# Mixture-of-experts items of 64 tokens instead of 32, two column tiles wide instead of four

## The diff under test

SLOTS, the tokens of an item, goes from 32 to 64. Gate/up now fills two banks (gate in bank 0, linear half in bank 1), two column tiles of 64 in each; gather and down use two column tiles as well, and each column tile of down takes all eight chunks. The activations lie on all 128 partitions, so that the four elementwise steps read 128 x 512 values instead of 64 x 512; the buffer's unused half need not be zeroed any more. The number of items per expert is worked out in the kernel from the counts of tokens: one for up to 64. The ring and the loads are as before.

```diff
-SLOTS = 32
-TILES = P // SLOTS
-XCOLS = D // TILES
+SLOTS = 64
...
-        act_pad = wo_mid[:, 0:512]
+        act, sig = wo_mid[:, 0:512], wo_mid[:, 512:1024]
...
                 for tt in range(TT):
-                    for b in range(TILES):
-                        last = pe.matmul(bank[3][SLOTS * b:SLOTS * (b + 1), 0:XCOLS], pick[:, tt, :],
-                                         h[:, tt, XCOLS * b:XCOLS * (b + 1)],
-                                         start=(tt == 0), stop=(tt == TT - 1))
+                    for b in range(2):
+                        last = pe.matmul(bank[3][SLOTS * b:SLOTS * (b + 1), :], pick[:, tt, :],
+                                         h[:, tt, 512 * b:512 * (b + 1)], start=(tt == 0), stop=(tt == TT - 1))
...
-                for c in range(XCOLS // P):
+                for c in range(4):
                     last = pe.transpose(bank[3][:, c * P:(c + 1) * P], xg[:, c * P:(c + 1) * P], ident[:, :])
...
-                        for q in range(TILES):
-                            o = part * 2 * D_FF + 512 * q
-                            last = pe.matmul(bank[0][SLOTS * q:SLOTS * (q + 1), :], xgT[:, c % 2, c // 2, :],
-                                             piece(PIECES_E * step + k)[:, o:o + 512],
-                                             start=(c == 0), stop=(c == KC - 1))
+                        for b in range(2):
+                            for j in range(2):
+                                o = part * 2 * D_FF + D_FF * b + 512 * j
+                                last = pe.matmul(bank[b][64 * j:64 * j + 64, :], xgT[:, c % 4, c // 4, :],
+                                                 piece(PIECES_E * step + k)[:, o:o + 512],
+                                                 start=(c == 0), stop=(c == KC - 1))
...
                         for j in range(2):
-                            r = 64 * j + SLOTS * (f % 2)
-                            last = pe.matmul(bank[2][r:r + SLOTS, :], actT[:, f % 4, SLOTS * (f // 4):SLOTS * (f // 4 + 1)],
+                            last = pe.matmul(bank[2][64 * j:64 * j + 64, :], actT[:, f % 4, 64 * (f // 4):64 * (f // 4 + 1)],
                                              piece(PIECES_E * step + GU_PIECES)[:, f * D + 512 * j:f * D + 512 * j + 512],
-                                             start=(f == 1), stop=(f >= KC - 2))
+                                             start=False, stop=(f == KC - 1))
...
-            v.memset(act_pad[2 * SLOTS:P, :], 0.0)
...
-                v.tensor_scalar(glu, bank[0][0:2 * SLOTS, :], SW_LIMIT, None, ALU.min).then_inc(glu_sb, 1)
-                v.tensor_scalar(lin, bank[0][2 * SLOTS:P, :], SW_LIMIT, -SW_LIMIT, ALU.min, ALU.max).then_inc(moe_v, 1)
+                v.tensor_scalar(glu, bank[0][:, :], SW_LIMIT, None, ALU.min).then_inc(glu_sb, 1)
+                v.tensor_scalar(lin, bank[1][:, :], SW_LIMIT, -SW_LIMIT, ALU.min, ALU.max).then_inc(moe_v, 1)
```

More of the change, by code:

```diff
@@ L318, in build @@
         at[0] = 2048
[L319 to L322, removed]
-        act_pad = wo_mid[:, 0:512]
+        xg = take(512)
+        xgT = take(512).rearrange("p (c b s) -> p c b s", b=2, s=SLOTS)
+        actT = take(512).rearrange("p (c s) -> p c s", s=P)
+        glu = take(512)
+        act, sig = wo_mid[:, 0:512], wo_mid[:, 512:1024]
         zeros = glu
-        glu, sig, act = (a[0:2 * SLOTS, :] for a in (glu, sig, act_pad))
         lin = half_act = act
@@ L960, in expert @@
                             pe.wait_ge(selb_sb, i + 1)
-                            for q in range(TILES):
-                                pe.matmul(bank[0][SLOTS * q:SLOTS * (q + 1), :], selb, bias3[:, 512 * q:512 * (q + 1)],
-                                          start=False, stop=False)
+                            for b in range(2):
+                                for j in range(2):
+                                    o = D_FF * b + 512 * j
+                                    pe.matmul(bank[b][64 * j:64 * j + 64, :], selb, bias3[:, o:o + 512],
+                                              start=False, stop=False)
                     scatter(i + 1)
@@ L971, in expert @@
                         last = pe.transpose(bank[0][:, q * P:(q + 1) * P],
-                                            act_pad[:, q * P:(q + 1) * P], ident[:, :])
+                                            act[:, q * P:(q + 1) * P], ident[:, :])
                     last.then_inc(tr_ps, 1)
@@ L981, in expert @@
                         o = 2 * D + 512 * j
-                        pe.matmul(bank[2][64 * j:64 * j + SLOTS, :], selb, bias3[:, o:o + 512], start=True, stop=False)
+                        pe.matmul(bank[2][64 * j:64 * j + 64, :], selb, bias3[:, o:o + 512], start=True, stop=False)
                     pe.wait_ge(actT_sb, i + 2)
@@ L1161, in take_tokens @@
                 sc.wait_ge(xg_ps, n)
-                sc.copy(xg, bank[3][:, 0:XCOLS]).then_inc(xg_sb, 1)
+                sc.copy(xg, bank[3][:, :]).then_inc(xg_sb, 1)
                 sc.wait_ge(xgT_ps, n)
-                sc.copy(xgT, bank[3][:, 0:KC * SLOTS].rearrange("p (c b s) -> p c b s", b=TILES, s=SLOTS)).then_inc(xgT_sb, 1)
+                sc.copy(xgT, bank[3][:, :].rearrange("p (c b s) -> p c b s", b=2, s=SLOTS)).then_inc(xgT_sb, 1)
             take_tokens(1)
@@ L1541, in gate_tokens @@
                     last = v.tensor_scalar(gated[:, tt, :].rearrange("p (q s) -> p q s", s=SLOTS),
-                                           iota_slot.unsqueeze(1).to_broadcast([P, TILES, SLOTS]), local[:, tt, bass.ds(i, 1)],
+                                           iota_slot.unsqueeze(1).to_broadcast([P, 2, SLOTS]), local[:, tt, bass.ds(i, 1)],
                                            igate[:, tt, bass.ds(i, 1)], ALU.is_equal, ALU.mult)
@@ L1567, in _ @@
                 v.wait_ge(tr_ps, i + 1)
-                v.tensor_copy(actT, bank[0][:, :].rearrange("p (c s) -> p c s", s=P)[:, :, 0:2 * SLOTS]).then_inc(actT_sb, 1)
+                v.tensor_copy(actT, bank[0][:, :].rearrange("p (c s) -> p c s", s=P)[:, :, :]).then_inc(actT_sb, 1)
                 v.wait_ge(gates_ps, i + 1)
```

## The computation

```python
logits = h @ w_router + b_router            # (256, 32)
top_v, top_e = lax.top_k(logits, 4); gate = softmax(top_v)
# tokens are grouped by expert; for the rows xb of expert e:
gu = xb @ w_gu[e] + b_gu[e]                 # (rows, 2048)
x_glu, x_lin = jnp.split(gu, 2, axis=-1)
x_glu = jnp.minimum(x_glu, 7.0); x_lin = jnp.clip(x_lin, -7.0, 7.0)
act = x_glu * sigmoid(1.702 * x_glu) * (x_lin + 1.0)
y = (act @ w_dn[e] + b_dn[e]) * gate        # summed into the token's row
```

## Where the time went without the edit

| | value |
|---|---|
| time, median of 3 | 1157.1 us |
| profiled execution, time | 1154.61 us |
| its span | 1152.4 us |
| granted TensorE clock, mean | 0.937 |
| TensorE matmul busy | 971.5 us (84%) |
| VectorE, ScalarE busy | 464.6 us, 280.1 us |
| gate/up matmuls (L954), records | 410.2 us busy, x3136 |
| down matmuls (L993), records | 179.4 us busy, x1568 |
| items (one Sigmoid of L1171 each) | 49 |
| bytes moved | 441.00 MB, mean 383 GB/s |
| share of the DMA in the chain that ended last | 54% |
| share of TensorE in it | 35% |

### Profiler output for the unedited kernel

The page is one execution under the profiler, slowest core; times in us unless marked ns, Lnnn a source line. Parts: engine busy times, 40 slices in busy tenths (PEclk is TensorE's granted clock), DMA queues, the critical chain, the costliest instruction groups (busy, mean ns, idle before and its releaser), DMA issues.

```text
span 1152.4 us, 20652 instructions
## 1 busy us (share of the span) xinstructions
PE 971.5 (84%) x8255; PEld 488.8 (42%) x8256; DVE 464.6 (40%) x1008; ACT 280.1 (24%) x421; POOL 15.6 (1%) x42
## 2 busy tenths in 40 slices
PE   7999999988669989666969969696997999979974
PEld 7899999733223333212323323232332333323321
DVE  5987777733113323111313313131332333323324
ACT  6734364211112212111212212121211122211211
POOL 4000000000000000000000000000000000000000
PEclk9999999989889999878989979898998999999987
DMA  9864267969998999999999999999999999999995
GB/s 292 278 240 146 75 256 305 387 257 435 429 427 338 421 429 437 434 430 428 436 431 429 433 434 431 427 437 434 430 428 436 433 427 433 435 430 428 437 433 224
DMA packets 38460, 441.00 MB, mean 383 GB/s; under 512 B 6832, under 2 KB 10400, under 8 KB 25376
## 3 DMA queue, kind: packets, MB, share of 16 engines
q1 hardware_dynamic: 38288, 440.56, 91.3%
q10 hardware_dynamic: 144, 0.04, 0.0%
HBM read 438.95 MB, written 1.05 MB: 382 GB/s over the span
## 4 chain that ended last, share of the span: by engine, by line
DMA 54%; PE 35%; DVE 6%; issue 2%; SPq 2%; ACT 1%; DVEq 0%
DMA ring<-in_w_gu 47%; PE bank L954 11%; DMA ring<-in_w_dn 7%; PE bank L993 6%; PE bank L634 4%; PE bank L635 4%; PE bank L636 4%; DVE wo_mid L1561 1%; DVE wo_mid L1563 1%; DVE wo_mid L1566 1%; PE bank L971 1%; SPq L423 1%; PE bank L982 1%; PE bank L705 1%; DVE split L1204 1%
## 5 line engine op out<-in xcount | busy, mean ns | idle before, releaser
L954 PE MATMUL bank<-ring,arena 128*32 128x512 f32 x3136 | 410.2, 664 | 116.1 <-DMA ring<-in_w_gu 115.0
L954 PEld LDWEIGHTS bank<-ring,arena 128*32 128x32 f32 x3136 | 119.7, 120 | 375.9 <-issue 240.2
L1560 DVE TENSOR_SCALAR arena<-bank 64x512 f32<-64x512 f32 x49 | 33.5, 683 | 433.7 <-PE bank L954 433.7
L993 PE MATMUL bank<-ring,arena 128*32 128x512 f32 x1568 | 179.4, 594 | 0.3 <-DMA ring<-in_w_dn 0.2
L1171 ACT ACTIVATE arena<-arena 64x512 f32<-64x512 f32 x49 | 30.9, 632 | 461.7 <-DVE arena L1560 461.7
L634 PE MATMUL bank<-split 128*128 128x256 f32 (+1 forms) x352 | 108.2, 308 | 1.9 <-DVE ring L1305 1.6
L635 PE MATMUL bank<-split 128*128 128x256 f32 (+1 forms) x352 | 106.4, 302 | 0.0
L636 PE MATMUL bank<-split 128*128 128x256 f32 (+1 forms) x352 | 106.3, 302 | 0.0
L993 PEld LDWEIGHTS bank<-ring,arena 128*32 128x32 f32 x1568 | 55.0, 109 | 84.5 <-issue 80.7
L1204 DVE TENSOR_TENSOR split<-ring,split 128x1024 fp32r<-128x1024 f32 x58 | 70.9, 1223 | 17.8 <-ACT split L1026 17.4
L1026 ACT CAST split<-ring 128x1024 fp32r<-128x1024 f32 x58 | 60.6, 1048 | 64.6 <-PE bank L636 63.4
(11 more groups left out here) (273 smaller groups left out, 835.0 us busy)
## 6 DMA issues: line engine op xcount, KB each, us to landing
ring<-in_w_gu SPq DMA_DIRECT2D x62, 4096.0 KB, 28.9
ring<-in_w_dn SPq DMA_DIRECT2D x30, 4096.0 KB, 21.7
ring<-in_w_in SPq DMA_DIRECT2D x10, 2048.0 KB, 10.1
ring<-in_w_gu SPq DMA_DIRECT2D x4, 2048.0 KB, 11.3
ring<-in_w_dn SPq DMA_DIRECT2D x2, 2048.0 KB, 9.5
ring<-in_w_dn SPq DMA_DIRECT2D x4, 1024.0 KB, 25.5
ring<-in_w_in SPq DMA_DIRECT2D x2, 1024.0 KB, 8.5
ring<-in_w_bm SPq DMA_DIRECT2D x2, 1024.0 KB, 5.1
```

The source lines that it names most:

```text
L954: last = pe.matmul(bank[0][SLOTS * q:SLOTS * (q + 1), :], xgT[:, c % 2, c // 2, :], piece(PIECES_E * step + k)[:, o:o + 512], start=(c == ...
L993: last = pe.matmul(bank[2][r:r + SLOTS, :], actT[:, f % 4, SLOTS * (f // 4):SLOTS * (f // 4 + 1)], piece(PIECES_E * step + GU_PIECES)[:, f ...
```

## Expected

The prediction took the weight stream, 29.1 us per expert, to bound the kernel, not TensorE. Its terms, -6.5 + 2.7 + 5.7 to 7.7, gave +1.9 to +3.9 us; it forecast 1160 us, range 1154 to 1166.

## On the chip

Slower: a run takes 1.1% more time than it did.

The kernel after took 1169.85 us (median of 4, 1169.13 to 1170.58) against 1156.84 us before (also median of 4): 13.0 us slower, ratio 1.0111, 95% interval 1.0098 to 1.0123. The profiled execution has a span of 1168.0 us, 15.6 above that of before.

A forecast was written before the change was run, and what follows sets the result against it.

The forecast's parts named there:

- The stream was to stay the limit: Expert loop: the weight stream at 29.1 us per expert, not TensorE at about 26 us an item, sets the pace.
- 26 us forecast: TensorE, one item: gate/up 13.8 us, down about 7, wider transposes and bias some 0.8 more; about 26 us.
- the stop of 5.6 to 6.5 us was to be saved: Stream from 350 to 370 us: saved second items win back its standstill for want of free pieces, counted as -6.5 us.
- The risk named at 1170 us: Item longer than 29.1 us, through low clock in short waits or an expert above 64 tokens near the end; ends near 1170.
- The first piece was to be released 2.7 us later: Stream's restart after item 0's first piece: first half 3.4 us longer, less about 0.7 for a dropped memset; +2.7 us.
- The end was to grow by 5.7 to 7.7 us: Last gate/up piece to end of down: 13.4 us becomes 19.1, or 21 where the clock falls; +5.7 to +7.7.
- The sum of +1.9 to +3.9 us: Whole kernel: -6.5 for the stop, +2.7 at the restart, +5.7 to 7.7 at the end.

## Looking back

### Why the prediction was wrong

The main cause of the 13.0 us, first. The weights of an expert come as three pieces into a ring of five places, and a place is loaded again only when the last item of the expert in it has released it. With items of 25.7 us TensorE is hardly faster than this stream of weights (29.1 us per expert), so it makes up the lag with which it starts only slowly. Expert 4, with 71 tokens, needs two such items, and it comes while TensorE is still behind: its first piece is released late, and the stream stands still for 12.3 us, where it had stood still for 6.5. With that expert moved from place 4 to place 16 alone, in exchange for one of 33 tokens, the kernel after took 1158.0 us instead of 1169.9, and the stop shrank to 2.1 us; the kernel before, with the same move, did not change (1155.7 against 1156.6 us), as its stop of 6.5 us came back at the new place with 7.1.

Taken against the kernel before, from the routing tables on, the parts are: item 0 begins 0.4 us sooner; the first load for a freed piece comes 3.0 us later after the start of item 0; the stop is longer by 12.3 - 6.5 = 5.8 us; the end is 19.1 - 13.4 = 5.7 us longer. That makes 14.1 us for 13.1 between the two traces and 13.0 between the medians. Of the 1.0 us that is too much, 0.6 were gained between the end of the stop and the last gate/up piece (761.6 us against 762.2). Of the 15.6 us between the spans of the two profiled executions, 2.5 lie ahead of the routing tables; they are scatter between executions, as the kernel before with the experts exchanged shows, which had its tables 2.4 us later than without.

Point by point:

- The stream was to stay the limit. That is right for its rate (29.1 us per expert, 425 to 434 GB/s), and the item was sized well, 26 us forecast, 25.7 measured. But a limit by averages left out the state at the start. When item 0 begins, the gate/up pieces of two experts already lie in the ring. From there TensorE ran back to back up to 496 us. It began expert 4 at 341.86 us; before, it had reached that expert so early that it waited 6.00 us for the piece and began at 322.57.
- Nearly every expert needs one item, so the stop of 5.6 to 6.5 us was to be saved: this is the step that failed. The forecast counted -6.5 us and the runs show +5.8, a miss of 12.3 us in this one term. It had taken the pause near 360 us for a matter of second items in general. It belonged to the one expert of 71 tokens, with three items before and two after. The trace before could have shown it: later in the run TensorE worked through several two-item experts in a row without waiting for the stream, from 903 to 1011 us, and the stream moved 432 GB/s from 900 to 1000; it paused at one place only.
- The risk named at 1170 us was a low clock in short waits or an expert above 64 tokens near the end. The measured 1169.9 lies beside that number by luck: no sum led to it, the granted clock was 0.980 in the mean, the expert came near the start, and TensorE set the pace only up to 496 us.
- The first piece was to be released 2.7 us later, a first half longer by 3.4 less 0.7 for a dropped memset: right. It came 3.0 us later after the start of item 0, and item 0 began 0.4 us sooner after the routing tables. With half of that first half left out (and of the one of every fifth expert behind it), and the heavy expert at place 16, the load was issued 5.4 instead of 8.8 us after the start of item 0, and the time fell by 2.1 us. Where the long stop follows, its end is set by TensorE's back-to-back row and not by the stream, so that the start would act through that row; no run tests this.
- The end was to grow by 5.7 to 7.7 us: right, 5.7, since the clock stayed high. With half of the last expert's open matmuls left out, the stretch from its last gate/up piece to the end of down fell from 19.1 to 13.7 us.
- The sum of +1.9 to +3.9 us is close to what the kernel does where its one heavy expert doesn't come early: with that expert at place 16 it took 1158.0 us against 1155.7 for the kernel before with the same move, +2.3 us, and against 1156.6 for the kernel before as it was, +1.4 us, ratio 1.0013 (1.0002 to 1.0023).

### What to carry to other kernels

That the work per expert is on average shorter than the stream's time for it does not keep the stream going: ask how far behind the consumer starts, how much it gains per step, and whether the heaviest step comes before it has caught up. Fewer items of up to twice the length are no gain where the second items ran in the engine's idle time anyway, and the longer item is paid at both ends, before the first release and after the last arrival. When a pause in a stream is to be counted as saved, find out first which unit of work causes it.

### What the runs showed of the hardware

In all six profiled executions the weights came at 429 to 435 GB/s over windows of 50 us and more in which no stop fell; a gate/up load of 4 MB took 28.9 us (median) from issue to landing, three times the 9.7 us of a piece, so two others were queued ahead of it. The Trainium skill, DMA: Bandwidth & Descriptors, "Where 436 GB/s comes from", puts the ceiling of the fabric at 435 GB/s; the trace agrees with that figure, 432 GB/s from 900 to 1000 us in the kernel before. For loads from HBM it names about 358 GB/s as what binds; here, with one core at work, the measurement is above that and decides.

Waits of TensorE that differ by a microsecond had different prices. After waits of 1.52 us (the kernel after) and 1.70 us (with the heavy expert at place 16) the 24 records of the last half took 5.37 us; after 2.55 us (with the first halves shortened as well) they took 6.83, with a granted clock of 0.50 (1.2 GHz) at their start, and after 4.39 us in the kernel before, the same count, in four column tiles, took 4.48 us where 2.6 would do. So some 1.5 to 1.9 us of an earlier arrival were given back by the clock. The Trainium skill, TensorE: Matmul & The Clock Gate, "HAM oscillation — how this bites in real kernels", describes thin matmuls between waits for data that start at the low clock; the trace of before agrees, with a granted clock of 0.78 from 305 to 335 us, while after it was 1.00 from 455 to 485 us, where nothing waited.

The part ahead of the experts varied: the routing tables were done at 230.20 and 232.58 us in the two profiled executions of the kernel before (as it was, and with the experts exchanged) and at 232.66, 231.97, 232.13 and 230.14 in the four of the kernel after and its variants, though no edit acts on what lies before them. From the tables to item 0 it was then 5.0 to 5.1 us in the former and 4.7 in the latter. Stretches are better compared from there than from the start of the span.
